# A hybrid decoder step on eight cores: the first loads asked for ahead of the branch to each core's program

## The chip, the cores and the metric

The kernel is one program for the 8 cores of one Trainium2 chip. The metric is the device time in microseconds of the slowest core. Each core has five engines (TensorE or PE, VectorE or DVE, ScalarE or ACT, GpSimd or POOL, SyncE or SP), an SBUF of its own and 16 DMA engines; SP issues nearly all of this kernel's loads. All times below are in microseconds (us) unless marked ns.

## The reference

One layer of a decoder on 512 prompt tokens and 8 requests with 4 new tokens each:

```
h = rms_norm(x) @ w_in            # 2048 -> 8192: q, k, v, u, gate_attn, gate_pool
o_attn = stick_breaking(norm(q), norm(k), v)     # requests: over 2048 cached keys
o_pool = (windowed means of u, less u) @ w_pool * pool_scale
x = x + (sigmoid(gate_attn) * (o_attn @ w_attn_proj) + sigmoid(gate_pool) * o_pool) @ w_out
x = x + (silu(gate) * up) @ w_down               # gate, up from rms_norm(x) @ w_gate_up, 5632 wide
```

All is float32. Outputs are x, the new keys and values, and the last 15 rows of u.

## The kernel before

Tokens are dealt to the cores, and every core reads all the weights once. They come as one list, STREAM, of 444 chunks (`PLACES`), each 128 partitions by 2 by 512 floats (524 KB), in one order for all cores. Of the prompt a core needs the tokens up to the end of its share, so the cores differ in how many key and value tiles they make. There are four roles (class `Role`, lines 342 to 345): `few4` (cores 3 and 5: four tiles of keys, no request), `few3` (cores 1, 6, 7: three tiles, one request), `few2` (cores 2 and 4: two tiles, two requests) and `many` (core 0: one tile, 92 tokens, one request). In the profile the tiles of the first three are named few_..., those of the last many_....

`programs(s)` writes five instruction streams for each role. `by_role` (line 1783) runs on each engine: it reads the role's number from HBM into a register (`value_load`, line 1784) and goes through nested tests (`choose`, line 1790). The role at index 0 of ROLES is the one reached with no jump to far code; the others are jumped to. In the kernel before that one is `few4`.

SP's program for a role (`sync`, lines 710 to 718) asks for, in this order: the parameters `par` (line 710, 91 KB); then for each place n of the stream the pieces of the turned input rows due there (line 713), chunk n (`load`, line 707), and behind chunk 3 the constants and the page table (lines 716, 718). The input rows `x_raw` are 16 tiles of TOK columns (512 for `few4`, 388 for `few3`, 264 for `few2`, 132 for `many`: the tiles and the requests' own tokens), in 8 pieces of two tiles; `pieces` puts pieces 0 to 7 at places 0, 1, 2, 4, 5, 7, 8 and 9. Chunk n waits for its slot of SBUF to have been read (`HELD_BY`); the first five slots of every role (`RAW`) have no such wait, and after them there are others, so that SP runs ahead until the transfers queue.

ScalarE takes the pieces (`normed_input`, line 1032: times the norm's gain, rounded, then squared), and the high half of a key or value chunk (line 1029); VectorE makes the low halves (lines 1338, 1344); GpSimd adds the two halves of the rows (`few_xq`, line 1690) and sums the squares (line 1694); TensorE multiplies key and value chunks in three passes (line 739) and the others in one from the raw chunk (line 806). Their order is the stream's: on ScalarE, at place 0, piece 0, the high half of chunk 0, pieces 1 and 2, the high half of chunk 3, pieces 3 and 4. From place 24 or so the attention's steps lie between the chunks, with the cached pages gathered by GpSimd.

`Memory` (line 391) lays out SBUF for each role; two roles' layouts lie over each other, since a core runs one only.

Of the kernel before, what the change touches and what calls it, by code (L numbers as in the profile page):

```python
# [8 lines left out]
F32 = mybir.dt.float32  # L9
# [7 lines left out]
P = 128  # L17
# [326 lines left out]
few = lambda tiles, every: Role(f"few{tiles}", FEW - NT * REQ[f"few{tiles}"], tiles * P, REQ[f"few{tiles}"], True, every, 1, 6 - (tiles == 2), 2, 5, 3)  # L344
ROLES = [few(4, 5), few(3, 3.5), few(2, 2.25), Role("many", MANY, P, REQ["many"], False, 4.5, 2, 5, 4, 3, 3)]
NAMED = {s.name: s for s in ROLES}
# [42 lines left out]


class Memory:


    def __init__(self, nc, s):
        base = -(-nc.sbuf_base // 64) * 64
        size = (nc.sbuf_top - base) // 64 * 64
        used = [0]

        def run(offset, *specs):
# [28 lines left out]
        of_request = lambda name, *rest: [(f"{name}{q}", *rest) for q in range(s.REQ)]  # L428
        self.raw = run(0, *landing(s.RAW))
        no_pages = landing(IN_PAGES - 1) if not s.REQ else []  # L430
        beside_keys, in_values = (landing(1 if no_pages else IN_PAGES), landing(IN_V)) if s.HALVES else ((), ())
        pad = lambda name, size: (f"under_{name}", [P, size // 4], F32)
        pairs, after_kv = region(ring("w_hi", s.PARTS, F32R) + ring("w_lo", s.PARTS, F32R),
                                 landing(2 * s.PARTS) if s.HALVES else ())
# [8 lines left out]
        (self.const, self.par, self.ms, self.root, self.rstd, self.pages, self.pages_f, self.index_f,  # L443
         self.index_k, self.index_v, self.hms, self.hroot, self.hinv, self.qg), = region((
            ("const", [P, s.C_WIDTH], F32), ("par", [P, G_WIDTH], F32), ("ms", [P, 8], F32),
            ("root", [P, 8], F32), ("rstd", [P, 8], F32), ("pages", [P, REQUESTS * NPAGE], I32),
# [25 lines left out]
        if not s.HALVES:  # L472
# [12 lines left out]

        under_kT = [("under_kT", [P, PAIRS, s.SPACE], F32)]
        in_kT = landing(2) if s.HALVES else [pad("sample", 148192 - 148064)] + landing(4)
        under_vs = [("hold", [P, PAIRS, s.SEQ], F32), pad("hold", 2 * 4 * KC * COL)] if s.COMPACT else []
        (self.kT, self.v, *under_vs, self.kTs, self.vs), (self.x_raw,), after, under_v, more_pair, in_kT = region(
            (("kT", [P, PAIRS, s.SPACE], F32), ("v", [P, 2, s.SPACE // P, COL], F32), *under_vs, ("kTs", [P, PAIRS, max(s.NS, NT)], F32),  # L490
             ("vs", [S_TILE + max(s.NS, NT), AW], F32)),
            (("x_raw", [P, KD, s.TOK], F32),), [both("mix_x", KD), both("h_x", KD)] + (
                landing(7) if s.HALVES else [both("o_x", PAIRS)]),
            [pad("kT", 4 * PAIRS * s.SPACE)] + list(in_values) if s.HALVES else (),
            [pad("kT_v", 4 * PAIRS * s.SPACE), ("w_hi_v", chunk, F32R), ("w_lo_v", chunk, F32R)] if s.HALVES else (),
            in_kT if s.HALVES else [pad("mix", 8 * KD * s.ROWS)] + in_kT)
        if s.HALVES:
# [51 lines left out]
def build(nc, a, o):  # L549
    with ExitStack() as ctx, nc.psum_tensor("ps", [P, 8, COL], F32) as ps:  # L550
# [61 lines left out]
        turned, scaled, t_hi_made, t_made = sem("turned"), sem("scaled"), sem("t_hi_made"), sem("t_made")  # L612

        def programs(s):
            mem = Memory(nc, s)

# [71 lines left out]
            def sync(sp):  # L688
# [20 lines left out]

                sp.dma_start(mem.par[:, :], a["par"]).then_inc(par_in, 16)  # L710
                for n in range(PLACES):
                    for i in pieces(n):
                        sp.dma_start(mem.x_raw[:, KC * i:KC * i + KC, :], a["xT"][:, KC * i:KC * i + KC, 0:s.TOK]).then_inc(x_in[i], 16)  # L713
                    load(n)
                    if n == CONST_AT:
                        sp.dma_start(mem.const[:, :], a["const"][:, 0:s.C_WIDTH]).then_inc(const_in, 16)
                        if s.REQ:
                            sp.dma_start(mem.pages[:, :], a["pages"]).then_inc(pages_in, 16)
                    if n == s.PSC_AT:
                        sp.wait_ge(used, s.PSC_FROM + 1)  # L720
# [303 lines left out]
            def scalar(act):  # L1024
# [6 lines left out]
                def normed_input(i):  # L1031
                    act.wait_ge(x_in[i], 16)
                    for kt in range(KC * i, KC * i + KC):
                        nc.scalar.activation(mem.xb_hi[:, kt, 0:s.TOK], mem.x_raw[:, kt, :], ACT.Copy,
                                             scale=mem.par[:, G_1 + kt:G_1 + kt + 1]).then_inc(x_hi_made, 1)
                    if i >= 2:
                        act.wait_ge(x_summed, KC * (i - 1))
                    nc.scalar.square(mem.sq[i % 2][:, :, :], mem.x_raw[:, KC * i:KC * i + KC, :]).then_inc(x_squared, 1)

# [295 lines left out]
            def vector(dve):  # L1335
# [5 lines left out]
                def input_rest(i):  # L1341
                    for kt in range(KC * i, KC * i + KC):
                        dve.wait_ge(x_hi_made, kt + 1)
                        nc.vector.scalar_tensor_tensor(
                            out=mem.xb_lo[:, kt, 0:s.TOK], in0=mem.x_raw[:, kt, :], scalar=mem.par[:, G_1 + kt:G_1 + kt + 1],
                            in1=mem.xb_hi[:, kt, 0:s.TOK].bitcast(F32), op0=ALU.mult, op1=ALU.subtract).then_inc(x_lo_made, 1)
# [570 lines left out]
```

## Time and profile before

| what | us |
|---|---|
| median of three runs | 843.25 (841.83 to 854.76) |
| the profiled execution's own time | 840.11 |
| its span, first to last instruction, on its slowest core (4) | 838.3 |
| spans of cores 0 to 7 | 818.6, 827.0, 832.4, 806.8, 838.3, 808.8, 825.0, 835.0 |

The span leaves out 1.8 us of the execution's own time. In the rows below SPq is SP issuing a transfer; "issue" in the chain of waits is time in which the engine waited for nothing that the profile shows.

### The profile page before, as it was taken

What the parts mean: (1) busy time and instruction counts of PE and PEld (TensorE: products, weight loads), DVE (VectorE), ACT (ScalarE), POOL (GpSimd) and SP (SyncE); (2) the same over time, 40 slices, a digit from 0 to 9 for tenths busy, and PEclk for the clock granted to TensorE, in tenths of its full rate; (3) what the DMA queues carried; (4) which work ended last, traced back from release to release, by engine and by line L of the source; (5) the groups of instructions that cost most, each with busy time, mean ns of one, the idle gap of its engine ahead of it and who ended that gap; (6) DMA issues with size and microseconds to landing.
All of it is one profiled execution on the core that took longest, in us unless ns stands there. A gap on an engine that the chain in (4) does not pass through costs nothing.

```text
span 838.3 us, 8162 instructions; the slowest of 8 cores (806.8 to 838.3 us)
## 1 busy us (share of the span) xinstructions
PE 626.8 (75%) x3144; PEld 225.0 (27%) x3144; DVE 208.2 (25%) x373; ACT 186.6 (22%) x360; POOL 95.6 (11%) x117
## 2 busy tenths in 40 slices
PE   0888899888787769875997676677767776766785
PEld 0443444355444435421331111111111111111110
DVE  1511521375656266106221011011010010000000
ACT  2511411465456235240131010011001010000000
POOL 1530000033343345000000000000000000000000
PEclk9989899999798889996999999999999999999998
DMA  4999999979989699999999999999999999999995
GB/s 115 320 332 337 332 351 337 355 244 404 356 303 361 247 321 334 325 309 361 328 332 333 325 333 330 326 334 333 329 336 333 336 335 327 334 333 330 333 412 226
DMA packets 76775, 272.08 MB, mean 325 GB/s; under 512 B 8785, under 2 KB 10961, under 8 KB 76592
## 3 DMA queue, kind: packets, MB, share of 16 engines
q1 hardware_dynamic: 67024, 237.00, 83.6%
q0 software_dynamic: 9696, 34.39, 11.7%
q8 instruction: 29, 0.48, 0.2%
q14 instruction: 26, 0.21, 0.1%
HBM read 270.22 MB, written 1.23 MB: 324 GB/s over the span
## 4 chain that ended last, share of the span: by engine, by line
DMA 58%; PE 26%; DVE 5%; issue 4%; SPq 3%; ACT 3%; another core or an unknown queue 1%; POOL 0%; ACTq 0%; DVEq 0%
DMA few_raw<-weights 53%; PE ps L806 9%; PE ps L739 9%; DMA few_psc<-pool_scale 2%; PE ps L950 2%; PE ps L891 2%; DMA few_kc<-cache_k,few_index_k 1%; SPq L707 1%; PE ps L771 1%; DMA few_vc_b<-cache_v,few_index_v 1%; ACT few_w_hi L1029 1%; DVE few_w_lo L1338 1%; SPq L713 1%; PE ps L907 1%; PE ps L878 1%
## 5 line engine op out<-in xcount | busy, mean ns | idle before, releaser
L806 PE MATMUL ps<-few_raw,few_h_x 128*64 128x512 f32 x704 | 188.2, 621 | 77.4 <-DMA few_raw<-weights 77.0
L806 PE MATMUL ps<-few_raw,few_act_x 128*64 128x512 f32 x352 | 95.8, 627 | 35.4 <-DMA few_raw<-weights 34.9
L806 PEld LDWEIGHTS ps<-few_raw,few_h_x 128*64 128x64 f32 x704 | 36.6, 136 | 220.3 <-DMA few_raw<-weights 212.1
L739 PE MATMUL ps<-few_w_hi,few_xb_hi 128*128 128x512 f32 (+1 forms) x146 | 69.4, 475 | 30.7 <-DVE few_w_lo L1338 30.7
L806 PE MATMUL ps<-few_raw,few_xq 128*64 128x512 f32 x320 | 74.8, 605 | 0.8 <-POOL few_xq L1690 0.8
L1338 DVE TENSOR_TENSOR few_w_lo<-few_raw,few_w_hi 128x1024 fp32r<-128x1024 f32 x41 | 50.0, 1223 | 99.8 <-ACT few_w_hi L1029 97.7
L739 PE MATMUL ps<-few_w_hi,few_xb_lo 128*128 128x512 f32 (+1 forms) x146 | 62.5, 428 | 0.0
L739 PE MATMUL ps<-few_w_lo,few_xb_hi 128*128 128x512 f32 (+1 forms) x146 | 62.0, 425 | 0.0
L1029 ACT CAST few_w_hi<-few_raw 128x1024 fp32r<-128x1024 f32 x41 | 42.6, 1041 | 84.3 <-DMA few_raw<-weights 75.2
L806 PEld LDWEIGHTS ps<-few_raw,few_act_x 128*64 128x64 f32 x352 | 18.0, 136 | 112.4 <-DMA few_raw<-weights 111.2
L739 PEld LDWEIGHTS ps<-few_w_hi,few_xb_hi 128*128 128x128 f32 (+1 forms) x146 | 29.7, 203 | 59.0 <-DVE few_w_lo L1338 39.5
L1403 DVE TENSOR_TENSOR few_silu<-ps,few_silu 64x512 f32<-64x512 f32 x15 | 10.2, 682 | 124.7 <-ACT few_silu L1077 124.7
L1403 DVE TENSOR_TENSOR few_hid<-ps,few_hid 64x512 f32<-64x512 f32 x11 | 7.5, 683 | 126.0 <-ACT few_hid L1077 126.0
L1403 DVE TENSOR_TENSOR few_y<-ps,few_y 64x512 f32<-64x512 f32 x4 | 2.7, 683 | 125.8 <-ACT few_y L1077 125.8
L806 PEld LDWEIGHTS ps<-few_raw,few_xq 128*64 128x64 f32 x320 | 20.8, 137 | 42.4 <-issue 39.3
L739 PEld LDWEIGHTS ps<-few_w_lo,few_xb_hi 128*128 128x128 f32 (+1 forms) x146 | 29.6, 203 | 8.4 <-issue 0.5
L739 PEld LDWEIGHTS ps<-few_w_hi,few_xb_lo 128*128 128x128 f32 (+1 forms) x146 | 30.0, 205 | 5.6 <-issue 0.3
L1077 ACT ACTIVATE few_hid<-ps 64x512 f32<-64x512 f32 x11 | 6.5, 594 | 110.2 <-PE ps L806 110.2
L1077 ACT ACTIVATE few_y<-ps 64x512 f32<-64x512 f32 x4 | 2.4, 594 | 122.6 <-PE ps L806 122.6
L806 PE MATMUL ps<-few_raw,few_mix_x 128*64 128x512 f32 x128 | 28.6, 596 | 0.0
L1077 ACT ACTIVATE few_silu<-ps 64x512 f32<-64x512 f32 x15 | 8.9, 593 | 70.6 <-PE ps L806 70.6
L1717 POOL DMA_INDIRECT few_kc<-cache_k,few_index_k x16 | 16.2, 1012 | 46.5 <-PE ps L891 43.7
(178 smaller groups left out, 564.7 us busy)
## 6 DMA issues: line engine op xcount, KB each, us to landing
few_raw<-weights SPq DMA_DIRECT2D x444, 512.0 KB, 18.6
few_x_raw<-xT SPq DMA_DIRECT2D x8, 264.0 KB, 11.0
few_psc<-pool_scale SPq DMA_DIRECT2D x1, 512.0 KB, 20.5
few_x_own<-x_own SPq DMA_DIRECT2D x1, 512.0 KB, 20.4
y<-few_y SPq DMA_DIRECT2D x4, 128.0 KB, 12.3
few_const<-const SPq DMA_DIRECT2D x1, 340.5 KB, 11.1
few_kc<-cache_k,few_index_k POOLq DMA_INDIRECT x16
few_kc_b<-cache_k,few_index_k POOLq DMA_INDIRECT x16
```

What stands on the lines that cost most here:

```text
L707: sp.dma_start(raw(n)[:, :, :].rearrange("p k c -> p (k c)"), a["weights"][n]).then_inc(loaded[s.SLOT[n]], 16)
L713: sp.dma_start(mem.x_raw[:, KC * i:KC * i + KC, :], a["xT"][:, KC * i:KC * i + KC, 0:s.TOK]).then_inc(x_in[i], 16)
L739: mm = nc.tensor.matmul(out, x, w[:, k, :], start=start and i == 0, stop=stop and i == 2)
L771: mm = nc.tensor.matmul(ps[at:at + s.NS, S_KV, KV_COLS], mem.xq[:, KC * j + k, 0:s.NS], raw(n)[:, k, cols], start=j == 0, stop=last)
L806: mm = nc.tensor.matmul(bank(i)[k * s.ROWS:(k + 1) * s.ROWS, :], operand(i)[:, at, 0:s.ROWS], raw(n)[:, k, :], start=j == 0, stop=kt >= BL ...
L891: mm = nc.tensor.matmul(z[at:at + 32, :], mem.qs[s.request_of(u)][:, p, :], keys, start=p < 4, stop=p >= 4)
L950: mm = nc.tensor.matmul(S[at:at + 32, :], mem.samples[part % s.REQ][2][:, b * P + at:b * P + at + 32], values[:, :, j * P:(j + 1) * P], st ...
L1029: nc.scalar.copy(hi(n)[:, :, :], raw(n)[:, :, :]).then_inc(hi_made, 1)
L1077: nc.scalar.activation(to, bank(i)[rows, :], ACT.Copy, scale=scale).then_inc(*((low_kept, 1) if s.HALVES else (bank_free[BANK_OF[i]], 1)))
L1338: nc.vector.tensor_tensor(lo(n)[:, :, :], raw(n)[:, :, :], hi(n)[:, :, :].bitcast(F32), ALU.subtract).then_inc(lo_made, 1)
L1403: op = nc.vector.tensor_tensor(to, src, to, ALU.add)
L1717: pool.indirect_dma_start(pages_of(part, of_keys)[:, places(part).start + j, :], None, a[cache], bass.IndirectOffsetOnAxis(index[:, i:i + ...
```

## The change

SP issues seven transfers before it reads the role: the parameters, the first 1552 floats per partition of the input rows (`X_FIRST`, 795 KB), and chunks 0 to 4. They land at addresses that are now the same for all roles (class `Shared`). The host lays out `xT` without gaps between tiles, so that the head of the rows is one run for every role. In each role's program the pieces of x that lie whole in the head are waited for on its semaphore, and SP asks only for the rest: of piece 1 for `few4` (1552 of its 2048 floats are in the head), of piece 2 for `few2` (32 floats are left), of piece 2 for `few3`, whose pieces 0 and 1 are the head exactly, and of piece 5 for `many`. `few3` stands first in ROLES, and `few4` second.

```diff
+FIRST_CHUNKS, X_FIRST = 5, 2 * KC * (3 * P + NT)
-ROLES = [few(4, 5), few(3, 3.5), few(2, 2.25), Role("many", ...)]
+ROLES = [few(3, 3.5), few(4, 5), few(2, 2.25), Role("many", ...)]
+class Shared:
+    def __init__(self, nc):
+        at, made = -(-nc.sbuf_base // 64) * 64, []
+        for name, shape in [("par", [P, G_WIDTH]), *((f"raw_first{i}", [P, KC, COL]) for i in range(FIRST_CHUNKS)),
+                            ("x_raw", [P, KD * TOKENS])]:
+            made.append(nc.alloc_sbuf_tensor_at(name, shape, F32, offset=at))
+            at += -(-int(np.prod(shape[1:])) * 4 // 32) * 32
+        self.par, *self.raw, self.x_raw = made
+        self.end = at - 4 * KD * TOKENS
...
+            x_raw = lambda kt, end: mem.x_raw[:, kt * s.TOK:end * s.TOK].rearrange("p (k t) -> p k t", t=s.TOK)
+            x_arrived = lambda i: (x_in[0 if KC * (i + 1) * s.TOK <= X_FIRST else i], 16)
...
-                sp.dma_start(mem.par[:, :], a["par"]).then_inc(par_in, 16)
                 for n in range(PLACES):
                     for i in pieces(n):
-                        sp.dma_start(mem.x_raw[:, KC * i:KC * i + KC, :], a["xT"][:, KC * i:KC * i + KC, 0:s.TOK]).then_inc(x_in[i], 16)
-                    load(n)
+                        rest = slice(max(X_FIRST, KC * i * s.TOK), KC * (i + 1) * s.TOK)
+                        if rest.stop > X_FIRST:
+                            sp.dma_start(mem.x_raw[:, rest], a["xT"][:, rest]).then_inc(x_in[i], 16)
+                    if n >= FIRST_CHUNKS:
+                        load(n)
                     if n == CONST_AT:
...
                 def normed_input(i):
-                    act.wait_ge(x_in[i], 16)
+                    act.wait_ge(*x_arrived(i))
...
+        def first_loads(sp):
+            sp.dma_start(shared.par[:, :], a["par"]).then_inc(par_in, 16)
+            sp.dma_start(shared.x_raw[:, 0:X_FIRST], a["xT"][:, 0:X_FIRST]).then_inc(x_in[0], 16)
+            for n in range(FIRST_CHUNKS):
+                sp.dma_start(shared.raw[n][:, :, :].rearrange("p k c -> p (k c)"), a["weights"][n]).then_inc(loaded[n], 16)
...
             def _(sp):
+                first_loads(sp)
                 by_role(sp, 0)
```

What each role's layout holds beside these is as before; the region with the keys, which lay over `x_raw`, is moved with it to the front.

## Rows read from the trace of the kernel before

**Rows 1.** All cores: span and mean granted TensorE clock.

```profile
core 2: 832.4 us, clock 0.962
...
core 4: 838.3 us, clock 0.952
core 5: 808.8 us, clock 0.974
core 6: 825.0 us, clock 0.977
core 7: 835.0 us, clock 0.972
```

**Rows 2.** Core 4, the page: the chain that ended last, and DMA issues.

```profile
DMA few_raw<-weights 53%; PE ps L806 9%; PE ps L739 9%; DMA few_psc<-pool_scale 2%; PE ps L950 2%; PE ps L891 2%; DMA few_kc<-cache_k,few_index_k 1%; SPq L707 1%; PE ps L771 1%; DMA few_vc_b<-cache_v,few_index_v 1%; ACT few_w_hi L1029 1%; DVE few_w_lo L1338 1%; SPq L713 1%; PE ps L907 1%; PE ps L878 1%
...
few_raw<-weights SPq DMA_DIRECT2D x444, 512.0 KB, 18.6
```

**Rows 3.** Windows of core 4: stretch, length, busy by engine, PEclk, DMA share, GB/s.

```profile
40.00:350.00 310.00, 259.65 (x1638) 135.44 (x1636) 139.79 (x269) 121.87 (x248) 80.28 (x89) 0.92 0.95 330
350.00:800.00 450.00, 323.74 (x1334) 75.17 (x1332) 52.19 (x80) 47.93 (x84) 0.53 (x1) 0.97 1.00 332
...
800.00:815.00 15.00, 12.71 (x48) 2.18 (x44) 1.37 (x2) 0.59 (x1) 0.00 (x0) 1.00 1.03 413
```

**Rows 4.** Windows of core 5, late and early.

```profile
800.00:806.00 6.00, 0.76 (x4) 0.00 (x0) 1.37 (x2) 0.59 (x1) 0.00 (x0) 0.88 0.14 33
...
8.00:16.00 8.00, 4.11 (x10) 3.28 (x11) 6.92 (x8) 7.39 (x9) 5.49 (x5) 1.00 1.03 397
```

**Rows 5.** Windows 2 to 16 us of cores 4, 5, 6 and 7, in that order.

```profile
2.00:16.00 14.00, 0.00 (x0) 0.00 (x0) 0.00 (x0) 1.91 (x3) 0.59 (x3) 1.00 0.28 68
...
2.00:16.00 14.00, 4.11 (x10) 3.28 (x11) 7.41 (x8) 10.01 (x12) 6.28 (x8) 1.00 0.90 330
...
2.00:16.00 14.00, 0.00 (x0) 0.00 (x0) 2.73 (x3) 4.45 (x6) 2.96 (x6) 1.00 0.52 152
...
2.00:16.00 14.00, 0.00 (x0) 0.00 (x0) 0.00 (x0) 1.76 (x2) 0.69 (x3) 1.00 0.42 95
```

**Rows 6.** Core 4, the chain from its start (start, us, what).

```profile
0.74 0.90 SPq L1784
...
2.35 3.94 issue
6.30 4.28 SPq L710
```

**Rows 7.** Cores 6 and 7, the same place of their chains.

```profile
2.56 2.73 issue
5.28 2.18 SPq L710
...
2.29 3.94 issue
6.23 2.48 SPq L710
```

**Rows 8.** Core 5, timeline of SP: its first issue and its ninth.

```profile
2.33 0.39 SPq L710 DMA_DIRECT2D few_par<-par  x1
...
6.25 0.47 SPq L716 DMA_DIRECT2D few_const<-const  x1
```

**Rows 9.** Timeline of ScalarE, core 4: table load, pieces 0 and 2.

```profile
6.49 1.28 ACT L1034 ACT_TABLE_LOAD   x1 [6.49 <-issue]
15.37 0.92 ACT L1034 ACTIVATE few_xb_hi<-few_x_raw,few_par 128x264 fp32r<-128x264 f32 x2 [7.60 <-DMA few_x_raw<-xT]
...
21.23 0.92 ACT L1034 ACTIVATE few_xb_hi<-few_x_raw,few_par 128x264 fp32r<-128x264 f32 x2 [1.60 <-DMA few_x_raw<-xT]
```

**Rows 10.** Timeline of GpSimd, core 5: piece 1.

```profile
14.33 0.84 POOL L1690 TENSOR_TENSOR few_xq<-few_xb_hi,few_xb_lo 128x128 f32<-128x128 f32 x1 [1.35 <-DVE few_xb_lo L1344]
```

**Rows 11.** Timeline of PE, core 4, amid the attention.

```profile
307.26 1.19 PE L878 MATMUL ps<-few_kT,few_qblk 128*128 128x256 f32 x2 [6.59 <-issue]
```

More of the change, by code:

```diff
@@ L344 @@
 few = lambda tiles, every: Role(f"few{tiles}", FEW - NT * REQ[f"few{tiles}"], tiles * P, REQ[f"few{tiles}"], True, every, 1, 6 - (tiles == 2), 2, 5, 3)
-ROLES = [few(4, 5), few(3, 3.5), few(2, 2.25), Role("many", MANY, P, REQ["many"], False, 4.5, 2, 5, 4, 3, 3)]
+ROLES = [few(3, 3.5), few(4, 5), few(2, 2.25), Role("many", MANY, P, REQ["many"], False, 4.5, 2, 5, 4, 3, 3)]
 NAMED = {s.name: s for s in ROLES}
@@ L388, in prompt_order, with __init__ @@
     return (end_of(PART_OF[core]) - 1 - np.arange(TOKENS)) % TOKENS
+class Shared:
[7 more added lines that the diff above has]
+        self.end = at - 4 * KD * TOKENS
 class Memory:
-    def __init__(self, nc, s):
-        base = -(-nc.sbuf_base // 64) * 64
+    def __init__(self, nc, s, shared):
+        base = shared.end
         size = (nc.sbuf_top - base) // 64 * 64
         used = [0]
+        self.par, self.raw, self.x_raw = shared.par, list(shared.raw), shared.x_raw
         def run(offset, *specs):
@@ L428, in __init__ @@
         of_request = lambda name, *rest: [(f"{name}{q}", *rest) for q in range(s.REQ)]
-        self.raw = run(0, *landing(s.RAW))
         no_pages = landing(IN_PAGES - 1) if not s.REQ else []
@@ L432, in __init__ @@
         pad = lambda name, size: (f"under_{name}", [P, size // 4], F32)
+        under_kT = [("under_kT", [P, PAIRS, s.SPACE], F32)]
+        in_kT = landing(2) if s.HALVES else [pad("sample", 148192 - 148064)] + landing(4)
+        under_vs = [("hold", [P, PAIRS, s.SEQ], F32), pad("hold", 2 * 4 * KC * COL)] if s.COMPACT else []
+        (self.kT, self.v, *under_vs, self.kTs, self.vs), _, after, under_v, more_pair, in_kT = region(
+            (("kT", [P, PAIRS, s.SPACE], F32), ("v", [P, 2, s.SPACE // P, COL], F32), *under_vs, ("kTs", [P, PAIRS, max(s.NS, NT)], F32),
+             ("vs", [S_TILE + max(s.NS, NT), AW], F32)),
+            (pad("x_raw", 4 * KD * s.TOK),), [both("mix_x", KD), both("h_x", KD)] + (
+                landing(7) if s.HALVES else [both("o_x", PAIRS)]),
+            [pad("kT", 4 * PAIRS * s.SPACE)] + list(in_values) if s.HALVES else (),
+            [pad("kT_v", 4 * PAIRS * s.SPACE), ("w_hi_v", chunk, F32R), ("w_lo_v", chunk, F32R)] if s.HALVES else (),
+            in_kT if s.HALVES else [pad("mix", 8 * KD * s.ROWS)] + in_kT)
+        if s.RAW > FIRST_CHUNKS:
+            self.raw += region(landing(s.RAW - FIRST_CHUNKS))[0]
         pairs, after_kv = region(ring("w_hi", s.PARTS, F32R) + ring("w_lo", s.PARTS, F32R),
@@ L442, in __init__ @@
                 at_pages, in_pages = [None, None] + at_pages, no_pages + in_pages
-        (self.const, self.par, self.ms, self.root, self.rstd, self.pages, self.pages_f, self.index_f,
+        (self.const, self.ms, self.root, self.rstd, self.pages, self.pages_f, self.index_f,
          self.index_k, self.index_v, self.hms, self.hroot, self.hinv, self.qg), = region((
-            ("const", [P, s.C_WIDTH], F32), ("par", [P, G_WIDTH], F32), ("ms", [P, 8], F32),
+            ("const", [P, s.C_WIDTH], F32), ("ms", [P, 8], F32),
             ("root", [P, 8], F32), ("rstd", [P, 8], F32), ("pages", [P, REQUESTS * NPAGE], I32),
@@ L484, in __init__ @@
         self.nat, self.hsq, self.silu, self.hid = nats[:-2], nats[-2:], late[0:2], late[2:4]
[L486 to L496, printed above, removed]
         if s.HALVES:
@@ L612, in build @@
         turned, scaled, t_hi_made, t_made = sem("turned"), sem("scaled"), sem("t_hi_made"), sem("t_made")
+        shared = Shared(nc)
         def programs(s):
-            mem = Memory(nc, s)
+            mem = Memory(nc, s, shared)
             POOL_STEPS = 4 + 4 * 2 * (1 + s.REQ)
@@ L1031, in normed_input @@
                 def normed_input(i):
-                    act.wait_ge(x_in[i], 16)
+                    act.wait_ge(*x_arrived(i))
                     for kt in range(KC * i, KC * i + KC):
-                        nc.scalar.activation(mem.xb_hi[:, kt, 0:s.TOK], mem.x_raw[:, kt, :], ACT.Copy,
+                        nc.scalar.activation(mem.xb_hi[:, kt, 0:s.TOK], x_raw(kt, kt + 1)[:, 0, :], ACT.Copy,
                                              scale=mem.par[:, G_1 + kt:G_1 + kt + 1]).then_inc(x_hi_made, 1)
@@ L1037, in normed_input @@
                         act.wait_ge(x_summed, KC * (i - 1))
-                    nc.scalar.square(mem.sq[i % 2][:, :, :], mem.x_raw[:, KC * i:KC * i + KC, :]).then_inc(x_squared, 1)
+                    nc.scalar.square(mem.sq[i % 2][:, :, :], x_raw(KC * i, KC * i + KC)).then_inc(x_squared, 1)
                 def root():
@@ L1344, in input_rest @@
                         nc.vector.scalar_tensor_tensor(
-                            out=mem.xb_lo[:, kt, 0:s.TOK], in0=mem.x_raw[:, kt, :], scalar=mem.par[:, G_1 + kt:G_1 + kt + 1],
+                            out=mem.xb_lo[:, kt, 0:s.TOK], in0=x_raw(kt, kt + 1)[:, 0, :], scalar=mem.par[:, G_1 + kt:G_1 + kt + 1],
                             in1=mem.xb_hi[:, kt, 0:s.TOK].bitcast(F32), op0=ALU.mult, op1=ALU.subtract).then_inc(x_lo_made, 1)
@@ L1781, in build @@
         made = [programs(s) for s in ROLES]
+        assert all(s.SLOT[n] == n and s.TIMES[n] == 1 and s.HELD_BY[n] < 0 for s in ROLES for n in range(FIRST_CHUNKS))
+        def first_loads(sp):
[3 more added lines that the diff above has]
+                sp.dma_start(shared.raw[n][:, :, :].rearrange("p k c -> p (k c)"), a["weights"][n]).then_inc(loaded[n], 16)
         def by_role(engine, k):
@@ L1880 @@
         x[:s.TOK] = np.concatenate([sample, prompt[seen]])
+        xT = np.zeros((P, KD * TOKENS), prompt.dtype)
+        xT[:, :KD * s.TOK] = x[:s.TOK].T.reshape(KD, P, s.TOK).transpose(1, 0, 2).reshape(P, KD * s.TOK)
         x_own = np.zeros((MOST, D), prompt.dtype)
@@ L1887 @@
             "const": constants(c),
-            "xT": np.ascontiguousarray(x.T.reshape(KD, P, TOKENS + REQUESTS * NT).transpose(1, 0, 2)),
+            "xT": xT,
             "x_own": x_own,
```

## The prediction

> **What bounds the kernel now.** I read the spans of the cores first, then the chain of waits, then windows over all cores, and last the first 20 us engine by engine.
>
> The spans [rows 1] say who decides: core 4 (`few2`) ends at 838.3, core 7 (`few3`) at 835.0, core 2 (`few2`) at 832.4; core 6 follows at 825.0, and core 5 (`few4`), which started without a jump, ends 29.5 us ahead of core 4. In core 4's chain [rows 2] the reader is to see that waits for weight chunks hold 53% of the span: from issue to landing a chunk takes 18.6 us at the median, and 524 KB at 0.33 MB per us take only 1.6, so about twelve chunks stand in the queue, and the wait is one for bandwidth. The windows [rows 3] say the same: DMA share 1.00 from 350 to 800 and 0.95 from 40 to 350. Core 4's end is its bytes over its rate, plus the time at which they began to flow.
>
> The rate is shared. While core 5 reads too, core 4 gets 332 GB/s; once core 5 stops (33 GB/s after 800), core 4 gets 413 [rows 3, 4]. And while core 4 had hardly begun, core 5 had 397 [rows 4, 5]. I take cores 4 and 5 as a pair from this. So what I need is how much earlier core 4's bytes flow, and what core 5 does to it at the end.
>
> When they begin now: core 4 moved 68 x 14 = 952 KB from 2 to 16 us [rows 5], which at 0.333 MB/us is as if it had flowed at full rate from 13.1. By the same sum core 7 began at 12.0 and core 6 at 9.6; core 5 moved 4.62 MB, which at its 397 GB/s is a start at 4.4, 2.0 after its first issue at 2.33 [rows 8].
>
> Why core 4 is late is its chain's head [rows 6]: SP reads the role from 0.74 and is past the tests at 2.35; then come 3.94 us with nothing to show, and the first issue in the jumped-to code takes 4.28 where core 5's, without a jump, takes 0.39 [rows 8]. I call the two together F: 8.2 us on core 4, 4.9 on core 6 and 6.4 on core 7 [rows 7].
>
> **The change, part by part.**
>
> Seven issues before the role. Core 5 issued eight transfers of these kinds between 2.33 and 6.25 [rows 8], 0.49 each. Seven take 3.4; larger x and a filling queue may make it 3.9; I take 3.65. SP starts at 0.74, where it now starts on the role, so bytes flow from 0.74 + 2.0 = 2.8 on every core. Reading the role and the tests (1.6, from 0.74 to 2.35) then end at 6.0 instead of 2.35. Nothing else waits for SP's role: the other engines read their own, as before.
>
> What the head covers. It is 91 + 795 + 5 x 524 = 3,507 KB, that is 10.5 us at 0.333, and so lasts until 13.3.
>
> `few3` (cores 1, 6, 7). No jump: the next issue is at 6.0 (the head's x, 795 KB, lands near 6 too, where core 7's ScalarE now gets piece 0 at 15.5), the queue never runs dry. Core 7's flow starts at 2.8 in place of 12.0, a lead of 9.2; core 6's lead is 6.8. Both read to the end together, so the lead counts in full, but for the 2.4 us by which core 6 now comes off less far ahead: 2.4 x (413 - 333)/413 = 0.5. Core 7: 835.0 - 9.2 + 0.5 = 826.3.
>
> `few2` (cores 2, 4). SP passes the tests at 6.0 and then pays F. With core 4's own 8.2 its first own issue, the 32 floats left of piece 2, ends at 14.2. From the end of the stalled issue at 10.58 [rows 6] to the flow at 13.1 there were 2.5, so the flow resumes at 16.7, 3.4 after the head ran out. That is a flow from 16.7 - 10.5 = 6.2, and the lead is 13.1 - 6.2 = 6.9. In general it is 15.1 - F, and 10.3 once F is under 4.8.
>
> The trace doesn't show a jump made while the core's own queue is full. Bounds for F: 4.9 from below (core 6, nothing moving beside it), and from above two of the longest "issue" gaps seen under full queues, 6.59 of PE in the attention [rows 11], so 13.2. I take 8.2, the only rows with the same jump to the same role, and with a neighbour that was already drawing 397 GB/s.
>
> No row shows what a fetch does behind 3.5 MB of loads on the same DMA engines. The Trainium skill, "DMA: Bandwidth & Descriptors", Queues, rings and completion order, says that each DMA engine takes its queue rows in turn, a packet at a time, and that refills have a row of their own; by it the sum stays at F near 8. Strict order behind the head would have the first fetch end at 13.3, 7.3 behind the tests, and with the second stall of 4.3 make F 11.6, a gain of 1.2.
>
> `few4` (cores 3, 5) loses what it had: it is now jumped to. Only piece 0 and half of piece 1 are in the head. Piece 1's rest is SP's first own issue; with F = 8.2 it flows at 16.7 and lands at 17.5 (254 KB, 0.8). GpSimd now gets piece 1 at 14.33 [rows 10]; after, with VectorE free, GpSimd gets it some 1.6 behind ScalarE, at 19.1. Core 5 falls back by 4.8, in general F - 3.4. It has 29.5 us of room, so this doesn't end it last (813.6), but for those 4.8 us core 4 reads at 333 instead of 413.
>
> The sum for core 4, in bytes: the lead is 6.9 x 0.333 = 2.30 MB, the neighbour takes back 4.8 x 0.080 = 0.38 MB, and the remaining 1.92 MB are saved at the last stretch's 413: 4.6 us. In general the gain is (0.333(15.1 - F) - 0.080(F - 3.4))/0.413 = 12.8 - F.
>
> The pair's share has a rule too. The Trainium skill, "HBM Reference", Specifications (TRN2), gives about 358 GB/s to a core whose neighbour also streams and about 425 alone; the trace's 332 and 413 are lower, and with the page's figures in the same sum the gain would be (0.358 x 6.9 - 0.067 x 4.8)/0.425 = 5.1. I go by the trace.
>
> Edits at nothing. The constants and the page table come behind chunk 4 instead of chunk 3, but are asked for at about 14 rather than 14.8. The new addresses and the gapless x change no count of bytes; x is 2.2 of 272 MB, so even 10% on its transfers is 0.6 us either way. ScalarE's table load ends at 7.8 [rows 9] and piece 0 has then landed, so it starts on it at 7.8 instead of 15.37.
>
> The slowest core is then core 4, 838.3 - 4.6 = 833.7, above core 2 (some 827.7) and core 7 (826.3). The profiled execution's own time is 840.1, so 835.5 on that footing; the shown median is 843.25, 3.1 above it, and measured like it the time is 843.25 - 4.6 = 838.6.
>
> **The rivals.**
>
> *Short fetches.* F = 4.9 as on core 6: no gap, lead 10.2, gain 7.9, 835.3. For it: core 6 shows it, and after the change the engines no longer fetch all at the same moment as SP. Against: no `few2` core shows it, and the queue is full.
>
> *Only the compute lead counts.* From 40 to 350 core 4's PE is busy for 84% and the DMA share is 0.95 [rows 3]: if PE's order sets that stage, the lead is that of the pieces of x. Piece 2 now starts at 21.23 [rows 9]; after the change its last 32 floats are the first thing behind the gap, at 16.9. Lead 4.3, so (0.333 x 4.3 - 0.38)/0.413 = 2.5, 840.7. Against: a longer full queue in front of a stage at 0.95 is rarely lost.
>
> *Slower: the fetch is held up by the loads put ahead of it.* Place: SP's two stalls behind the tests on cores 2 and 4 (and 3 and 5). Price: 1 us for each us of F. It turns from gain to loss at F = 12.8. With 6.59 twice it is 13.2, a loss of 0.4, 843.7; with 16 it would be 846.5. For it: the 6.59 of PE came under full queues [rows 11], and `few2`'s F beside a reading neighbour is longer than core 6's. Against: SP's code is short, and 8.2 was paid with HBM already drawn on.
>
> **How the numbers follow.** The forecast, F from 6 to 10.5 and the lead kept, 0.55; short fetches 0.18; only the compute lead 0.14; slower 0.13. The likeliest gives 838.6. The low end is short fetches, 835.3, less 3 for a run like the profiled one, 832.3; the high end is the slower case, 843.7, plus 1.3 for the spread between the two lower runs: 845.0. A measurement of this kernel tells about 2% (17 us) from no change: under 826.4 would need more than the whole 10.3 us lead, over 860 an F of 30. Chances: faster 0.02, same 0.96, slower 0.02.
>
> **What would show it.** SP's first issue at about 0.74 on all cores, and the role read behind seven issues. Windows 2 to 16: core 7 some 315 GB/s (from 95), core 4 some 250 with a dip between 13 and 17. Core 4's chain: an "issue" of some 4 us behind the tests at 6.0, then a long L713. ScalarE's piece 0 at about 7.8 on core 4 and 6 on core 7. Spans: core 7 some 9 lower, core 4 some 5, core 5 some 5 higher. Wrong if core 4's F is far from 8, if its bytes at 16 us lead by 6.9 us and its end by much less, or if core 5 doesn't move.

## The result, and the profile after

The changed kernel took 838.43 us (median of 20 runs, 832.45 to 854.92) against 845.42 for the kernel before, run beside it (median of 20, 839.12 to 855.98). The ratio is 0.9924, 95% interval 0.9897 to 0.9952: 0.8% faster, by less than the 2% that count here. It rests, like every ratio and core median below, on the fast runs (16 of the changed kernel's 20; in the others one die took over 1% longer than the other at a lower clock, or the run was over 1.5% above the fastest), so it differs a little from the ratio of the two medians. The profiled execution took 835.11.

All cores after the change, span and granted TensorE clock:

```profile
core 2: 833.3 us, clock 0.962
core 3: 817.1 us, clock 0.980
core 4: 831.3 us, clock 0.955
core 5: 817.5 us, clock 0.978
core 6: 822.4 us, clock 0.971
core 7: 814.8 us, clock 0.984
```

Against [rows 1] core 4 has gained 7.0, core 7 20.2, core 5 has lost 8.7, and core 2, at 833.3 (832.4 before), ends last. In all 16 runs of the changed kernel that this comparison rests on it is core 2. One profile of each kernel is too little for a statement on one core, so below the medians of each core's span over many runs on one chip are used, not these single ones.

The chain that ended last (core 2) and two kinds of transfer, from the page:

```profile
DMA few_raw<-weights 37%; DMA raw_first<-weights 13%; PE ps L832 11%; PE ps L765 8%; DMA few_vc_b<-cache_v,few_index_v 3%; DMA few_psc<-pool_scale 2%; DMA few_kc<-cache_k,few_index_k 2%; PE ps L976 2%; PE ps L917 1%; PE ps L797 1%; DVE few_w_lo L1364 1%; SPq L1818 1%; ACT few_w_hi L1055 1%; SPq L731 1%
...
few_raw<-weights SPq DMA_DIRECT2D x345, 512.0 KB, 18.5
...
x_raw<-xT SPq DMA_DIRECT2D x1, 776.0 KB, 6.0
```

The kernel is still bound by its weights: 37% and 13% of the chain (`raw_first` are the five slots with common addresses) against 53% on core 4 [rows 2], with the same 18.5 us from issue to landing. The last line is the head of the input rows (776 KiB, the 795 KB of the prediction), landed 6.0 us after its issue.

The start of core 4's chain (start, us, what):

```profile
5.71 3.47 SPq L1818
...
9.20 2.13 SPq L1818
...
11.53 5.02 issue
16.54 0.33 SPq L738
```

Here is what I had not foreseen. The first of the seven issues is at 0.76, the last ends at 5.66, but reading the role (L1818, two loads of a register) then takes 3.47 + 2.13 = 5.6 us where it took 1.4 [rows 6]. SP is past the tests at 11.5, not 6.0. The gap marked "issue" is 5.02, and the first own issue has no stall (0.33 against 4.28). So the step that I called F is 5.3, not 8.2, yet it ends at 16.9, not 14.2. The two parts depend on each other: over the 21 jumped cores in the traces of this kernel, a1, a3 and b2 SP is past the tests anywhere from 10.6 to 14.4, and the first own issue comes from 15.8 to 17.5, so that, by and large, the later the read ends, the shorter the gap (6.96 on core 0 of a1, 2.65 on core 2 of b2). Core 7, with no jump, ends its read at 12.1 and goes straight on:

```profile
5.57 4.68 SPq L1818
...
10.28 1.85 SPq L1818
...
12.43 0.33 SPq L738
```

Windows 2 to 16 us of cores 4, 5, 6 and 7, in that order (columns as in [rows 3]):

```profile
2.00:16.00 14.00, 1.00 (x2) 0.83 (x3) 3.47 (x5) 5.03 (x8) 3.35 (x6) 1.00 0.87 254
...
2.00:16.00 14.00, 0.00 (x0) 0.00 (x0) 3.33 (x3) 4.50 (x5) 3.49 (x6) 1.00 0.87 255
...
2.00:16.00 14.00, 3.42 (x8) 2.74 (x9) 4.69 (x5) 5.85 (x8) 5.40 (x9) 1.00 0.98 285
...
2.00:16.00 14.00, 1.95 (x5) 1.57 (x6) 4.26 (x5) 5.96 (x8) 3.90 (x8) 1.00 0.95 268
```

Core 4 went from 68 to 254 GB/s (some 250 were forecast), core 7 from 95 to 268 (315 were), core 5 from 330 down to 255 [rows 5]. The full windows of 0 to 16 and 16 to 40 us, added up, give the leads in bytes at 40 us against the trace of before: core 4 +1.3 MB and core 2 +1.4 (3.8 and 4.2 us at 0.333 MB/us; 6.9 forecast), core 7 +2.6 (7.6 us; 9.2), core 6 +1.9 (5.7; 6.8), core 5 -1.8 (-5.5; -4.8).

ScalarE of core 4: the table load, pieces 0 and 2:

```profile
9.71 1.28 ACT L1060 ACT_TABLE_LOAD   x1 [9.71 <-issue]
11.01 0.92 ACT L1060 ACTIVATE few_xb_hi<-x_raw,par 128x264 fp32r<-128x264 f32 x2
...
18.59 0.92 ACT L1060 ACTIVATE few_xb_hi<-x_raw,par 128x264 fp32r<-128x264 f32 x2 [3.84 <-DMA x_raw<-xT]
```

Piece 0 had landed, as forecast, but ScalarE's own way to its code is 3.2 us longer than before (9.71 against 6.49, [rows 9]), so it starts at 11.01, not 7.8. I had put this at nothing, as ScalarE's own read of the role isn't moved; what the 3.2 us go with stands under c1 and c2. Piece 2 starts at 18.59 (16.9 forecast, 21.23 before).

Later windows of core 4:

```profile
40.00:350.00 310.00, 263.77 (x1726) 138.03 (x1726) 142.50 (x271) 125.17 (x254) 79.48 (x84) 0.93 0.95 338
350.00:800.00 450.00, 319.40 (x1266) 70.99 (x1262) 49.53 (x75) 45.21 (x78) 0.00 (x0) 0.97 1.00 336
800.00:815.00 15.00, 10.80 (x42) 1.98 (x40) 0.00 (x0) 0.00 (x0) 0.00 (x0) 1.00 1.00 377
```

Against [rows 3] the last stretch falls from 413 to 377 GB/s, as core 5 is there longer; but from 40 to 350 core 4 has 338 instead of 330. That gain was in no term of my sum. It comes with another difference between the two traces: ahead of one copy, at 283 us in the trace before and at 274 in this one, ScalarE of core 4 stood 4.40 and 1.21 us (b2 below); on core 2, which stood 1.21 before and 5.54 here, the rate fell from 338 to 333.

### The profile page after: what moved, and what is told of

It reads as the page before. It is cut to its first block, busy times and chain, and to the rows that moved or that the text cites. A ratio compares the mean times of both kernels' runs of the same rounds, so it can differ in the third digit from the quotient of the medians.

```text
span 833.3 us, 8161 instructions; the slowest of 8 cores (814.8 to 833.3 us)
## 1 busy us (share of the span) xinstructions
PE 620.1 (74%) x3144; PEld 222.2 (27%) x3144; DVE 208.3 (25%) x373; ACT 186.5 (22%) x360; POOL 95.4 (11%) x117
## 4 chain that ended last, share of the span: by engine, by line
DMA 57%; PE 25%; issue 5%; DVE 5%; ACT 3%; SPq 3%; POOL 1%; another core or an unknown queue 1%; DVEq 0%; ACTq 0%
DMA few_raw<-weights 37%; DMA raw_first<-weights 13%; PE ps L832 11%; PE ps L765 8%; DMA few_vc_b<-cache_v,few_index_v 3%; DMA few_psc<-pool_scale 2%; DMA few_kc<-cache_k,few_index_k 2%; PE ps L976 2%; PE ps L917 1%; PE ps L797 1%; DVE few_w_lo L1364 1%; SPq L1818 1%; ACT few_w_hi L1055 1%; SPq L731 1%
## 5 line engine op out<-in xcount | busy, mean ns | idle before, releaser
L832 PE MATMUL ps<-few_raw,few_h_x 128*64 128x512 f32 x584 | 156.9, 622 | 61.9 <-DMA few_raw<-weights 61.1
L832 PE MATMUL ps<-few_raw,few_act_x 128*64 128x512 f32 x288 | 77.7, 618 | 31.2 <-DMA few_raw<-weights 31.1
L832 PEld LDWEIGHTS ps<-few_raw,few_h_x 128*64 128x64 f32 x584 | 30.2, 136 | 181.4 <-DMA few_raw<-weights 174.9
L832 PE MATMUL ps<-few_raw,few_xq 128*64 128x512 f32 x232 | 54.6, 600 | 1.0 <-DMA few_raw<-weights 1.0
L832 PE MATMUL ps<-raw_first,few_h_x 128*64 128x512 f32 x120 | 32.1, 616 | 14.5 <-DMA raw_first<-weights 14.4
L1364 DVE TENSOR_TENSOR few_w_lo<-few_raw,few_w_hi 128x1024 fp32r<-128x1024 f32 x21 | 25.7, 1223 | 56.0 <-ACT few_w_hi L1055 56.0
L832 PEld LDWEIGHTS ps<-few_raw,few_act_x 128*64 128x64 f32 x288 | 14.2, 134 | 93.8 <-DMA few_raw<-weights 93.8
L1364 DVE TENSOR_TENSOR few_w_lo<-raw_first,few_w_hi 128x1024 fp32r<-128x1024 f32 x20 | 24.9, 1247 | 36.5 <-ACT few_w_hi L1055 35.4
L1055 ACT CAST few_w_hi<-few_raw 128x1024 fp32r<-128x1024 f32 x21 | 21.9, 1041 | 46.4 <-DMA few_raw<-weights 40.8
L1055 ACT CAST few_w_hi<-raw_first 128x1024 fp32r<-128x1024 f32 x20 | 20.7, 1040 | 29.5 <-DMA raw_first<-weights 26.8
## 6 DMA issues: line engine op xcount, KB each, us to landing
few_raw<-weights SPq DMA_DIRECT2D x345, 512.0 KB, 18.5
y<-few_y SPq DMA_DIRECT2D x4, 128.0 KB, 12.8
```

The lines of the kernel that those rows point to most:

```text
L832: mm = nc.tensor.matmul(bank(i)[k * s.ROWS:(k + 1) * s.ROWS, :], operand(i)[:, at, 0:s.ROWS], raw(n)[:, k, :], start=j == 0, stop=kt >= BL ...
L1055: nc.scalar.copy(hi(n)[:, :, :], raw(n)[:, :, :]).then_inc(hi_made, 1)
L1364: nc.vector.tensor_tensor(lo(n)[:, :, :], raw(n)[:, :, :], hi(n)[:, :, :].bitcast(F32), ALU.subtract).then_inc(lo_made, 1)
```

## Experiments

"Core medians" are of each core's spans over the runs that a comparison rests on, with the kernel before run between them on the same chip. Kernels a1 to a4 ran on one chip, b1 to c3 on another.

**a1: the change once more,** to have it beside the others.

> The changed kernel again, to have the spans of every core of both kernels from several executions. Ratio 0.992 as measured. Theory A (a core's end is its bytes over its rate, so it moves with the lead of its bytes at 40 us, less what its neighbour takes): by the bytes moved up to 40 us the leads are 4 us on cores 2 and 4, 8 on core 7, 6 on core 6, and minus 6 on cores 3 and 5; core 2 should end 1.5 to 5 us earlier than before, core 7 some 8, core 3 some 6 later. Rival B (core 2 gains by something else, such as less traffic of the other cores in the middle): core 2's gain is above 6 us though its lead is 4.

Measured: 0.9966 (0.9945 to 0.9986). Core medians against before: core 2 -2.0 (838.5 to 836.5, the slowest in both), core 4 -7.0, core 7 -5.5, core 6 -6.6, core 3 +12.0, core 5 +8.2. Theory A held for core 2; core 3 moved twice as far as the 6 us expected, and core 7 less than the 8. The role's read is slow again, 3.0 + 3.7 on core 4 and 4.9 + 3.6 on core 2.

**a2: the order of the roles alone,** the kernel before with

```diff
-ROLES = [few(4, 5), few(3, 3.5), few(2, 2.25), Role("many", ...)]
+ROLES = [few(3, 3.5), few(4, 5), few(2, 2.25), Role("many", ...)]
```

> The kernel before with few3 first in ROLES and nothing else of the change. Theory A: cores 2 and 4 begin as before, their neighbours 3 and 5 are jumped to and fall back by about 8 us, so cores 2 and 4 lose 8 x 0.080/0.413 = 1.5 us: ratio 1.002. Cores 1, 6 and 7 gain 5 to 9. Rival B (a neighbour that falls back leaves cores 2 and 4 more rate while both need it, at the start and from 350 on): cores 2 and 4 gain, ratio 0.997 or less.

Measured: 1.0011 (0.9975 to 1.0047). Core 4's chain:

```profile
2.35 3.63 issue
5.98 2.22 SPq L710
```

Cores 3 and 5, now jumped to (3.78 and 2.90 on core 5), end 11.3 and 7.2 later, core 4 4.9 earlier, core 2 1.5 later. The second stall of core 4 has halved (2.22 against 4.28) with a neighbour that also jumps; what sets it isn't shown. Core 2 lost what theory A said, while core 4 gained, as B said, and neither theory has both. Order alone gives nothing that the interval shows; with a3 below, it is the loads ahead that gain.

**a3: the loads alone,** the changed kernel with `few4` first again.

```diff
-ROLES = [few(3, 3.5), few(4, 5), few(2, 2.25), Role("many", ...)]
+ROLES = [few(4, 5), few(3, 3.5), few(2, 2.25), Role("many", ...)]
```

> The changed kernel with few4 first in ROLES as before: only the loads ahead of the role. Theory A: cores 2 and 4 as in the changed kernel, but their neighbours don't fall back, which gives 6 x 0.080/0.413 = 1.2 us more: ratio 0.990; cores 1, 6, 7 pay the jump and end some 5 later than in the changed kernel, still under core 2. Rival B (the neighbour's falling back helps): slower than the changed kernel, ratio 0.995 or more.

Measured: 0.9958 (0.9928 to 0.9989), not to be told from a1, and not the 0.990 of theory A. Cores 3 and 5 have no jump here, and still end 9.0 and 6.7 later than before, against 12.0 and 8.2 in a1. So most of what sets `few4` back is not the jump.

**a4: the role read first,** then the seven loads, then the tests.

```diff
         def by_role(engine, k):
             role = engine.value_load(a["role"])
+            if k == 0:
+                first_loads(engine)
...
             def _(sp):
-                first_loads(sp)
                 by_role(sp, 0)
```

> The changed kernel, but SP reads the role before it issues the seven loads, and branches behind them. In the changed kernel the read behind the loads took 5.6 us on core 4 where it takes 1.4 with nothing queued. Theory C (the read is slow because loads are in the queues): read 1.4 us, loads from 2.2, tests past at 6.0, first own issue at 11.3 instead of 16.5, no gap in the flow; bytes flow from 4.2 instead of 2.8; the lead of cores 2 and 4 at 40 us grows from 4 to 9, which is 4 us less time, and the neighbours fall back less, 1 us: ratio 0.987. Rival D (the lead beyond 4 us is lost in the middle, where PE sets the pace): ratio 0.991 to 0.993.

Measured: 0.9952 (0.9924 to 0.9980). The chain of core 4:

```profile
0.74 0.90 SPq L1818
...
7.24 6.56 issue
```

The read is back at 0.90 + 0.49, so what makes it slow is its place behind the seven issues. On core 7 the first own issue comes at 6.42 instead of 12.43: a role without a jump saves all that its read had cost there, 6.0 us. On the jumping cores the gap grows to 6.6 (core 4) and 7.1 (core 2), where I had expected the 5.0 of the change, so the first own issue is at 13.80 and 14.73, not 11.3; part of what the read frees, the jump takes. The lead of core 4 at 40 us is 2.3 MB instead of 1.3, core 2's 1.9 instead of 1.4; the end gained nothing that the interval shows: neither the 0.987 of theory C nor the 0.991 to 0.993 of D.

**b1: is the read slow for everybody, or only behind SP's own issues?** ScalarE reads the role once chunk 0 has landed, in the thick of the loads, having issued nothing.

```diff
             def _(act):
+                act.wait_ge(loaded[0], 16)
```

> The changed kernel, but ScalarE waits for chunk 0 to land before it reads the role, so that its read falls into the time in which the loads flow, with no issue of its own ahead of it. Looked at on cores 1, 6 and 7, where no jump follows the read. Theory M (any read of the role is slow while this core's DMA engines and HBM are full): ScalarE's table load begins 5 to 6 us after chunk 0's landing at about 8. Rival Q (only SP's read is slow, since it stands behind SP's own issues): it begins 1.5 to 2 us after it.

One run. The two loads of ScalarE on cores 2, 4 and 6:

```profile
8.56 2.91 ACTq L1818
11.50 0.62 ACTq L1818
...
11.04 0.93 ACTq L1818
12.00 0.56 ACTq L1818
...
9.69 2.24 ACTq L1818
11.95 3.52 ACTq L1818
```

On seven cores the two loads together take 1.5 to 3.5 us, on core 6 5.8; SP behind its issues takes 5.4 to 7.8 in the trace of the changed kernel and 4.9 to 7.4 in this one. Against the 1.4 us of an idle start ScalarE's place amid the traffic adds 0.1 to 2.1, and on core 6 4.4. I took the rest for SP's own, a read of HBM that waits behind the issues of the same engine, but this run doesn't show it, as the reads don't fall at the same moment: SP's first load starts at 4.6 to 6.0 and takes 2.8 to 5.2 us, ScalarE's starts only at 8.6 to 11.0. SP's second load, which starts at 8.8 to 9.8, takes 1.4 to 2.3 (4.3 on core 6), and ScalarE's first 0.9 to 2.9: nothing there tells the two engines apart. A read by an engine that has issued nothing, at 5 us, would decide it, and no run has one.

**b2: a stall in the middle.** On one of the two `few2` cores ScalarE stands still ahead of the first copy of `few_oT`, though the product that it copies is done. Cores 2 and 4 of the changed kernel:

```profile
275.26 0.35 ACT L1234 COPY few_oT<-ps 128x224 f32<-128x224 f32 x1 [5.54 <-remote]
...
273.70 0.35 ACT L1234 COPY few_oT<-ps 128x224 f32<-128x224 f32 x1 [1.21 <-PE ps L950]
```

In the kernel before it was core 4 that stood (4.40), and core 2 that took 1.21. The theory was a fetch of code at an unlucky place; 170 instructions that are never run, put ahead of ScalarE's code for `few2`, move that place.

```diff
+                    if k == 2 and i == 1:
+                        with engine.If(role < 0):
+                            for _ in range(170):
+                                nc.scalar.copy(shared.par[:, 0:1], shared.par[:, 0:1])
```

> The changed kernel with 170 ScalarE instructions that never run put behind few4's program, which moves few2's and many's ScalarE code by 171 places and nothing else. In the traces core 2's ScalarE stands 4.6 to 6.2 us ahead of its first copy to few_oT, some 4 us after the product it waits for had ended. Theory F (a fetch of ScalarE's code, 25 places behind a multiple of 256 in that engine's program, held up while GpSimd gathers pages): the stand at few_oT is 1.2 us or less on cores 2 and 4, core 2 ends 4 to 5 us earlier, ratio 0.991. Rival G (it waits for data): the stand stays, core 2 ends at 836 as before.

Core 4 of b2:

```profile
279.09 0.34 ACT L1234 COPY few_oT<-ps 128x224 f32<-128x224 f32 x1 [5.46 <-remote]
```

It didn't go, and the theory falls. What the traces do show: on the first chip it is core 2 in all four, on the second core 4 in b2, b3, b4, c1, c2 and c3, 4.6 to 6.8 us against 1.2 on the other. (In b3 the theory had put it at the second copy; it stayed at the first.) In b1, on the second chip, it is core 4 too. The core that stands is also the slowest one: with the kernel before, core 2 in 28 of 30 runs on the first chip, core 4 in 21 of 22 and in 12 of 16 on the second. Its cause stays open. As one more measurement of the change b2 gives 0.9943 (0.9911 to 0.9975), core 4 -4.3, core 2 -5.0.

**b3: `few2` first,** with the role read first: the two slowest cores have no jump.

```diff
+ROLES = [few(2, 2.25), few(3, 3.5), few(4, 5), Role("many", ...)]
```

> a4 (role read first) with few2 first in ROLES, so that cores 2 and 4 have no jump, and few3 and few4 have. Bytes of cores 2 and 4 flow without a gap from 4.2: their lead at 40 us is 8 to 9 us, from 6 to 7 in a4. Theory D (lead beyond some 4 us is lost in the attention stage, whose page gathers take longer behind a fuller queue): core 2's pool_scale load is asked for at 349 to 352 as in all kernels so far, and the end changes only by theory F. By F few2's ScalarE code now stands so that the place of the stall is the second copy to few_oT, not the first; core 2 at 832 to 834. By theory A without loss core 2 would end at 829 or earlier. Ratio 0.991 by D with F, 0.987 by A.

Measured: 0.9925 (0.9896 to 0.9954); core 4 -6.3, core 2 -7.6. At 40 us they lead by 2.8 and 2.9 MB, 8.5 us: 0.5 to 1.0 MB more than in a4, for an end that is no better than b4's below. The ratio is that of theory D, with part of the lead lost on the way.

**b4 and c3: `few4` first, role read first** (a3 and a4 together), twice.

> a4 (role read first) with few4 first in ROLES. Cores 3 and 5 have neither the slow read nor a jump: they should end near 809, from 816 and 815 in a4. Theory A (each us that the neighbour ends earlier gives cores 2 and 4 0.19 us): core 2 ends 1.3 us earlier than in a4's 835.2, ratio 0.994. Rival B (the neighbour's early going takes rate away in the attention stage): core 2 no earlier than in a4.

> b4's kernel once more, as the yardstick for c1 and c2 on this chip and as a second measurement of the fastest version. If its lead over the kernel before is real, its ratio is 0.989 to 0.995 (b4: 0.992), with cores 2 and 4 each 5 to 8 us ahead of before and cores 3 and 5 some 8 us behind.

Measured: 0.9918 (0.9893 to 0.9942) and 0.9948 (0.9905 to 0.9990), 835.5 and 836.3 us. Core 4 -6.5 and -3.9, core 2 -7.5 and -8.0. It beats the kernel before both times; against the change itself (b2, same chip) the difference of 0 to 2 us is inside the intervals. Cores 3 and 5, expected near 809, end at 815 and 814, with no jump and a quick read: a miss, which c1 and c2 take up.

**c1 and c2: one chunk and three chunks ahead** instead of five, else as b4.

```diff
-FIRST_CHUNKS, X_FIRST = 5, 2 * KC * (3 * P + NT)
+FIRST_CHUNKS, X_FIRST = 1, 2 * KC * (3 * P + NT)
```

> The version with the role read first and few4 first (b4), but only one chunk (instead of five) is asked for at the place common to all roles, so that the pieces of x stand between the chunks again as in the kernel before. Open: why cores 3 and 5 (few4) end 8 us later than before in every version, with no jump and a quick read too. Theory O (the order: chunks 1 to 4 stand ahead of the pieces of x that few4's GpSimd chain starts from): cores 3 and 5 end at 807 to 809 again, their first PE near 12, x_own near 350. Rival L (what is common to all versions apart from the order: the layout of SBUF, the gapless x, the neighbour core that starts earlier and takes bytes): they end at 814 to 816 still. For cores 2 and 4 the head is 1.4 MB instead of 3.5, so the queue runs dry in the jump: I expect their lead at 40 us to be some 2.1 MB (6 us) less than b4's, and their ends 3 to 6 us later than b4's.

> As c1, with three chunks at the common place. Theory O: cores 3 and 5 halfway, 810 to 812 (chunks 1 and 2 still ahead of the pieces). Rival L: 814 to 816. Cores 2 and 4: lead at 40 us about 1 MB less than b4's, ends 1.5 to 3 us later than b4's.

Measured, with c3 as the third point (before: 807.6 and 808.0 for cores 3 and 5):

| | ratio | core 3 | core 5 | core 4 | core 2 | gap of the jump, cores 4 and 2 |
|---|---|---|---|---|---|---|
| c1, one chunk | 0.9991 (0.9954 to 1.0028) | +4.7 | +4.6 | -0.5 | -5.6 | 7.13, 5.14 |
| c2, three | 0.9963 (0.9926 to 1.0001) | +5.0 | +6.2 | -2.7 | -5.5 | 7.37, 6.17 |
| c3, five | 0.9948 (0.9905 to 0.9990) | +6.0 | +6.7 | -3.9 | -8.0 | 6.60, 7.00 |

One chunk ahead gains nothing clear of the interval, and core 4's gain grows with the chunks, as it must if the loads ahead are what gains; core 2's does so less evenly. Two more things follow. The order of chunks and pieces explains only 1.3 to 2.1 us of the setback of `few4` (3.5 if b4 is taken for c3); about 4.6 remain with one chunk ahead, so the cores end between the two theories. ScalarE of core 5, first in the kernel before, then in c1:

```profile
6.67 1.33 ACT L1034 ACTIVATE few_xb_hi<-few_x_raw,few_par 128x512 fp32r<-128x512 f32 x2 [3.08 <-DMA few_x_raw<-xT]
```

```profile
9.71 1.33 ACT L1060 ACTIVATE few_xb_hi<-x_raw,par 128x512 fp32r<-128x512 f32 x2 [6.11 <-DMA x_raw<-xT]
```

Its first work starts 3.0 us later. Two causes are at hand: piece 0 comes as a 795 KB transfer in place of 524 KB, and beside a neighbour that now reads as well (core 5 gets 246 GB/s in the first 16 us against 289). Neither was tried by itself. And the gap of the jump is as long behind one chunk (the start of the chains of cores 4 and 2) as behind five in a4 (6.56 and 7.1):

```profile
3.68 7.13 issue
```

```profile
4.30 5.14 issue
```

So it doesn't wait for the queue ahead of it to drain. Behind five chunks that is seen directly: in a4 cores 4 and 2 make their first own issue at 13.80 and 14.73, and the loads asked for ahead still flow, with 336 and 320 GB/s from 14 to 15 us and 278 and 264 in the next. Behind one chunk alone it wouldn't be: on core 4 of c1 nothing flows from 10 to 11, just ahead of its issue at 10.81.

The traces also hold the transfers that fetch code, which I had not read: the packets of kind "instruction", on queues 14 and 8, where the weights are on queue 1. On core 4 (queue, packets, MB, share of the 16 engines' time), in the kernel before from 3 to 5 us, then in a4 from 7.24 to 13.8:

```profile
q14 instruction: 4, 0.03, 5.6%
q8 instruction: 1, 0.02, 2.9%
```

```profile
q14 instruction: 3, 0.02, 1.9%
q8 instruction: 1, 0.02, 0.9%
```

In all thirteen traces each core whose role is jumped to has 9 to 11 of them, 8 or 16 KB each, between 2 and 20 us, and no core whose role stands at index 0 has one. So the jump does bring a fetch of code, and the gap lies where it is made. In the kernel before the first on core 4 starts at 3.22, 0.9 us after SP is past the tests. In the changed kernel the first starts at 8.07, though ScalarE has read its role by 2.8 in both, which fits the 3.2 us by which ScalarE is later at its code. In a4, in SP's gap from 7.24 on, the first starts at 9.98 and the last at 11.96. The packets don't name their engine, so which of them is SP's is not shown; but the loads ahead do hold the fetches up, by some us, though not until they have all landed.

The Trainium skill, "DMA: Bandwidth & Descriptors", Queues, rings and completion order, has each DMA engine take its queue rows in turn, a packet at a time. I had weighed this against strict order: the packets on rows of their own, and a4's issue while the head flows, speak for turns, and the wait of some us shows that a turn isn't had at once. The Trainium skill, "Runtime: NRT & Kernel Launch", Instruction fetch mechanics, says that a taken branch out of the window of code at hand forces a fetch before execution goes on. The runs agree, as the packets and the gap are on the jumped cores alone. The gap is 2.7 to 3.9 us with nothing asked for ahead, and 2.7 to 7.4 with loads ahead. What makes it 5 behind one chunk on core 2 and 7 on core 4 isn't shown.

## Why the prediction came out as it did

The size was right: 4.6 us forecast; four measurements of the change or what stands for it (the first comparison, a1, b2, and a3 with the other order) give ratios of 0.992 to 0.997, or 2.9 to 6.4 us. That the time itself met 838.6 within 0.2 is chance: it was reckoned from the 843.25 of three runs, and the kernel before took 845.42 when run beside, so that the gain in the first comparison was 6.4 to 7.0. The path was not right: several terms were off, in both directions.

- *Seven issues from 0.76 on, 3.65 us.* They took 4.9 on core 4 (0.76 to 5.66) and 3.6 on core 2: 1.3 too little on core 4.
- *Role and tests, 1.6 us.* This is the step that failed: 5.8 on core 4 (5.71 to 11.53), 7.0 on core 2 (4.41 to 11.43). I took the row of a read with an empty engine for a read behind seven issues, though the change moved it there. a4 shows that it is this place that costs; whether by the engine's own queue or by the traffic at that moment b1 leaves open.
- *F = 8.2.* It measured 5.3, near my short-fetch rival's 4.9, as the second stall (4.28) was gone. In sum the first own issue ended at 14.2 + 1.3 + 4.2 - 2.9 = 16.8 (16.87 measured), 2.7 later than forecast, and the lead was 3.8, not 6.9: 3.1 less. These two terms aren't independent, as a later end of the read shortens the gap, so the error of the read didn't count in full.
- *The slower rival, a fetch held up by the loads.* It fell by its size, as F stayed under 12.8 and the kernel gained. Its mechanism was there: the first instruction packet comes at 8.07 instead of 3.22, and the gap, 2.7 to 3.9 us without loads ahead, is 5.1 to 7.4 behind them when the read is quick (a4, b3, b4, c1 to c3). What hides it in F is that the second stall of 2.2 to 4.8 us is gone. It doesn't grow with the number of chunks (c1). The upper bound was misread: the 6.59 us of PE [rows 11] run through VectorE's block of pooling and end at 307.26, 0.1 us after VectorE's last step ahead of PE's next multiply, which points to a wait for VectorE and not to a fetch.
- *`few4` falls back by F - 3.4 = 4.8.* It fell back by 8 to 12, mostly for other reasons: 7 to 9 of it come without any jump (a3). Chunks ahead of its pieces make 1.3 to 3.5 of that (c1); a larger first transfer and a neighbour that reads too are left for the rest, and weren't separated.
- *The neighbour takes back 0.38 MB.* The sign of the sum was wrong. By the terms as measured, core 4 would gain only (3.8 x 0.333 - 8.2 x 0.080)/0.413 = 1.5 us; its medians gained 7.0 (a1) and 4.3 (b2). Where the rest comes from isn't shown. I had read it as one budget of the pair: what core 5 doesn't draw while it is behind, core 4 may (338 GB/s against 330 from 40 to 350). But that difference comes with ScalarE's stand, which moved from core 4 to core 2 between these two traces. In b2, where it is on core 4 as in the trace before, core 4 has 330 as before, though core 5 is down from 254 to 250; and core 2, whose neighbour fell back as well, went from 338 to 333. a2 still points to the pair: core 4 gained 4.9 there with only 2.4 us of its own start, but core 2 gained nothing. The size of this term isn't settled.
- *Only the compute lead counts.* Partly so on the core that decides. In b4 core 4's lead falls from 3.7 MB at 200 us to 2.5 at 360, core 2's from 2.9 to -0.1; in b2 from 2.2 to 1.8 and from 2.4 to 1.0; in a1 core 2's falls from 2.3 to -0.2, though there the trace of before had the stall of ScalarE on the other core, and this one on core 2. Over a1 to a4 the core that stands gained 2.0, -1.5, 4.0 and 3.3, the other 7.0, 4.9, 5.8 and 6.2.
- *Core 4 is the slowest.* Core 2 was in this comparison; which of the two it is goes with the chip, and I had one profile of one.

So the error of the read (4.2 too little) was met by F (2.9 too much) and by a gain of core 4 further on whose cause is open. By the forecast's own sign, an F far from 8, it was wrong on the way. That the total came out was in part luck.

## What to carry to other kernels

Ask for the first loads ahead of a branch, but read what the branch needs before them: a register read from HBM behind seven issues of the same engine cost 4.8 to 9.4 us (over all cores of the changed kernel, a1, a3, b1 and b2), ahead of them 1.3 to 1.4 (a4). The quick read freed 6.0 us on a core without a jump; at the end of the kernel no gain from it is clear of the intervals (a4 against a1, b4 and c3 against b2). When an instruction is moved, its old duration moves with it only if what stands ahead of it on its engine is the same. Count the engines whose instructions weren't moved too: their fetches of code share the DMA engines with loads that now come earlier. And before a difference between two traces is put down to the change, see whether something else moved between the cores, as ScalarE's stand did here.

## What the runs showed of the hardware that was not expected

- The two loads of the role: 0.90 + 0.49 us on an idle SP (core 4, before and a4), 3.71 + 1.68 to 4.45 + 3.36 behind seven issues (the changed kernel; 3.20 + 1.63 to 5.05 + 4.33 in a1), 0.93 + 0.56 to 2.24 + 3.52 on ScalarE amid the traffic some us later (b1).
- The fetch of code after a jump shows as packets of kind "instruction": 9 to 11 on every jumped core up to 20 us, none on the others. Their start moved from 3.22 to 8.07 on core 4 when 3.5 MB of loads were asked for ahead.
- The jump to another role: 2.7 to 3.9 us and then 2.2 to 4.8 in the first issue when nothing was asked for before it ([rows 6, 7] and a2); 2.7 to 7.4 and then 0.33 with loads ahead. The stall of the first issue goes when an issue has been made before; whether it is the first issue of an engine that has a price in itself stays open, as core 5 without a jump paid 0.39 for it.
- ScalarE's 4.4 to 6.8 us on one of two cores with the same program, the same one in all traces of a1 to a4 and in all of b1 to c3, with the product that it needs already there (on core 2 of the changed kernel it ends at 271.1, the copy starts at 275.3). Its cause is open.
